# The last two experts of a mixture-of-experts layer share one return product, and their weights are loaded in another order

**Profile.** How to read it: one execution, slowest core, us unless ns; L and a number is a source line. 1 busy time by engine, 2 the same in 40 slices (tenths; PEclk the granted TensorE clock), 3 DMA queues, 4 the chain that set the end, 5 groups by cost and what they waited for, 6 DMA issues and landing times.

```text
span 1436.6 us, 20588 instructions
## 1 busy us (share of the span) xinstructions
PE 1336.5 (93%) x8365; PEld 663.5 (46%) x8366; DVE 495.3 (34%) x1055; ACT 189.9 (13%) x407; POOL 101.9 (7%) x150
## 2 busy tenths in 40 slices
PE   6998879899999989999999999999999999999995
PEld 6887867687778523332333233333333333233231
DVE  3455556424551413232323223224222322233224
ACT  3221113323410300000000000000000000000001
POOL 1002032330000000000000000000000000000000
PEclk9999989899999999999999999999999999999998
DMA  6333248184488899999999999999999999999993
GB/s 213 118 93 91 64 108 269 41 276 146 150 215 341 337 431 429 431 430 431 431 431 431 431 431 432 430 430 431 431 429 433 430 432 431 431 432 430 431 431 133
DMA packets 94195, 479.94 MB, mean 334 GB/s; under 512 B 12740, under 2 KB 61110, under 8 KB 69176
## 3 DMA queue, kind: packets, MB, share of 16 engines
q1 hardware_dynamic: 85832, 452.00, 77.7%
q0 software_dynamic: 7600, 25.45, 4.9%
q10 hardware_dynamic: 704, 1.63, 0.3%
HBM read 478.60 MB, written 8.56 MB: 339 GB/s over the span
## 4 chain that ended last, share of the span: by engine, by line
DMA 33%; PE 32%; DVE 1%; issue 1%; ACT 0%; SPq 0%; DVEq 0%; ACTq 0%
DMA ring<-in_w_up 33%; PE bank L2430 18%; PE bank L2451 7%; PE bank L2405 2%; PE bank L2444 1%; PE bank L2417 1%; DVE x L2268 1%; PE bank L2387 1%; PE bank L2036 0%; PE bank L2022 0%; PE bank L2393 0%; DVE ring L2356 0%; PE bank L2043 0%; DVE x L2365 0%; PE bank L2014 0%
## 5 line engine op out<-in xcount | busy, mean ns | idle before, releaser
L2430 PE MATMUL bank<-ring,ex_work 128*64 128x512 f32 x2048 | 464.9, 603 | 24.4 <-DMA ring<-in_w_up 24.4
L2430 PEld LDWEIGHTS bank<-ring,ex_work 128*64 128x64 f32 x2048 | 140.9, 138 | 333.9 <-issue 274.3
L2451 PE MATMUL bank<-ring,ex_work 128*64 128x512 f32 x1024 | 233.6, 610 | 0.0
L2279 DVE TENSOR_SCALAR ex_work<-bank 128x512 f32<-128x512 f32 x32 | 22.1, 691 | 401.6 <-PE bank L2430 401.6
L2268 DVE TENSOR_TENSOR x<-bank,x 128x512 f32<-128x512 f32 (+1 forms) x192 | 117.2, 670 | 101.5 <-PE bank L2405 101.5
L2451 PEld LDWEIGHTS bank<-ring,ex_work 128*64 128x64 f32 x1024 | 72.2, 140 | 159.1 <-issue 159.1
L2405 PE MATMUL bank<-ex_work,ex_back 64*128 64x512 f32 x384 | 91.1, 606 | 1.5 <-ACT ex_work L2199 1.5
L558 PE MATMUL bank<-hT,w_group 128*128 128x264 f32 (+1 forms) x400 | 90.1, 387 | 0.0
L558 PEld LDWEIGHTS bank<-hT,w_group 128*128 128x128 f32 (+1 forms) x400 | 74.3, 186 | 14.7 <-issue 0.7
L2161 POOL DMA_INDIRECT ex_work<-scratch_h,ex_si x31 | 31.7, 1022 | 603.1 <-PE bank L2387 602.3
L2193 ACT ACTIVATE ex_work<-ex_work 128x512 f32<-128x512 f32 x32 | 20.1, 629 | 382.0 <-DVE ex_work L2279 382.0
(11 more groups left out here) (485 smaller groups left out, 1180.8 us busy)
## 6 DMA issues: line engine op xcount, KB each, us to landing
ring<-in_w_up SPq DMA_DIRECT2D x128, 2048.0 KB, 24.1
ring<-in_w_down SPq DMA_DIRECT2D x64, 2048.0 KB, 26.8
w_group<-in_w_in SPq DMA_DIRECT2D x12, 1024.0 KB, 5.3
w_cmp<-in_w_in SPq DMA_DIRECT2D x8, 1024.0 KB, 8.7
sel_rows<-in_w_out SPq DMA_DIRECT2D x8, 512.0 KB, 7.3
out_win_s<-in_state_win_kv POOLq DMA_DIRECT2D x1, 4088.0 KB, 28.9
x<-in_x_prompt SPq DMA_DIRECT2D x4, 512.0 KB, 4.9
win_rows<-in_state_win_kv SPq DMA_DIRECT2D x4, 512.0 KB, 4.9
```

What stands on the lines that cost most here:

```text
L2430: mm = mmul(banks[n // 2][lo:lo + SLOTS, :], B["xT"][:, k % 4, SLOTS * (k // 4):SLOTS * (k // 4) + SLOTS], slot_of(k)[:, 512 * n:512 * n + ...
L2451: mm = mmul(banks[4][SLOTS * n:SLOTS * n + SLOTS, :], B["hT"][:, k % 4, SLOTS * (k // 4):SLOTS * (k // 4) + SLOTS], slot_of(8 + 4 * half + ...
```

**Timings so far.**

| | before |
|---|---|
| time, median of 3 | 1438.75 us |
| profiled execution, its own time | 1438.51 us |
| its span | 1436.6 us |
| TensorE (PE) busy | 1336.5 us, 93% of the span |
| VectorE (DVE) busy | 495.3 us, 34% |
| granted TensorE clock, mean | 0.974 of full speed |
| last expert: bias of its down product, 4 matmuls | 1.07 us, from 1411.98 us |
| last expert: second half of the transposes of h, 4 matmuls | 0.74 us, from 1410.55 us |

**Reference program.**

```python
def clamped_swiglu(u):
    glu = jnp.minimum(u[..., :D_FF], SWIGLU_LIMIT)
    lin = jnp.clip(u[..., D_FF:], -SWIGLU_LIMIT, SWIGLU_LIMIT)
    return glu * jax.nn.sigmoid(SWIGLU_ALPHA * glu) * (lin + 1.0)
...
    def expert_chunk(args):
        xc, e = args
        return clamped_swiglu(xc @ w_up[e] + b_up[e]) @ w_down[e] + b_down[e]
    ys = lax.map(expert_chunk, (xs, chunk_e)).reshape(slots, D_MODEL)
    out = jax.ops.segment_sum(ys * slot_w[:, None], slot_tok, num_segments=n + 1)[:n]
    return out.reshape(shp)
...
    return x + moe_ffn(rms_norm(x, norm_ffn), w_router, b_router, w_up, b_up, w_down, b_down)
```

**Modification.** For the last two experts (30 and 31) the upper weights of 31 are loaded ahead of the lower weights of 30, and TensorE runs up(30), return(29), the transposes, up(31), down(30) with the transposes of 31 inside, down(31), and one return for both. The down products put expert 30 on partitions 0 to 63 and expert 31 on partitions 64 to 127, the left columns of the result in bank 4 and the right ones in bank 2; so a return matmul takes all 128 rows. The last 2 MB of lower weights are loaded in two pieces. ScalarE copies each column half of the rows when it is done; `last_hT` and `last_y` use buffers that are free by then.

```diff
--- before.py
+++ after.py
@@ -1810,7 +1810,7 @@
             B["x0"] = work[:, 7]
             B["rows"] = work[:, 0:6].rearrange("p (a b) c -> p a (b c)", a=3)
             for n in ("up_used", "down_used", "x_in", "x_turned", "xT_ready", "up_done", "g_ready", "sig_ready", "h_ready",
-                      "h_turned", "hT_ready", "down_done", "y_ready", "tw_read", "back_ready", "comb", "added", "u_read", "idx", "pick_up", "pick_down", "bias_in", "rows_stored", "table_read"):
+                      "h_turned", "hT_ready", "down_done", "y_ready", "tw_read", "back_ready", "comb", "added", "u_read", "idx", "pick_up", "pick_down", "bias_in", "rows_stored", "table_read", "last_left", "last_piece"):
                 S[n] = sem("ex_" + n)
 
         def route(st):
@@ -2072,6 +2072,8 @@
             early_banks = ((2, 7), (2, 4), (0, 2), (0, 3), (1, 5), (1, 6))
             late_banks = ((2, 4), (2, 2), (0, 3), (0, 5), (1, 0), (1, 1))
             LATE = 16
+            last_banks = ((0, 3), (1, 5), (2, 0), (0, 1), (1, 6), (2, 7))
+            last_hT, last_y = B["xT"], (B["y"], B["g"])
             linear_ok = sem("ex_linear_ready")
             root_in = sb(st, "root_table", [P, 1])
             names = ("w", "x_in", "x_turned", "xT", "up", "g", "lin", "sig", "l", "h", "h_turned", "hT", "down", "y_ready", "comb", "idx", "pick", "tw", "back", "added")
@@ -2123,10 +2125,20 @@
                                          ).then_inc(ring_in[slot], 16)
 
                     up(1, True)
-                    with sp.Fori(1, NEXP // 2) as pair:
+                    with sp.Fori(1, NEXP // 2 - 1) as pair:
                         for half in range(2):
                             up(2 * pair + half, True)
                             down(2 * pair + half, half, True)
+                    up(NEXP - 2, True)
+                    up(NEXP - 1, True)
+                    down(NEXP - 2, 0, True)
+                    sp.wait_ge(S["down_used"], NEXP - 2)
+                    sp.dma_start(pairs[6][:], a["w_down"][0][NEXP - 1, 0:512, :].rearrange("(p b c) n -> p b (c n)", b=2, c=2)).then_inc(ring_in[12], 16)
+                    sp.wait_ge(S["down_done"], NEXP - 2)
+                    pieces = a["w_down"][0][NEXP - 1, 512:1024, :].rearrange("(p b c) n -> p b (c n)", b=2, c=2)
+                    sp.dma_start(pairs[7][:, 0, :], pieces[:, 0, :]).then_inc(ring_in[14], 16)
+                    sp.dma_start(pairs[7][:, 1, :], pieces[:, 1, :]).then_inc(S["last_piece"], 16)
+
                     def further(c, e, first):
                         if not first:
                             sp.wait_ge(down_done, c)
@@ -2208,13 +2220,20 @@
                         rows(e - 1, True)
                     turned_h(LATE - 1)
                     rows(LATE - 1, True)
-                    with act.Fori(LATE, NEXP - 1) as e:
+                    with act.Fori(LATE, NEXP - 2) as e:
                         sigmoid(e)
                         turned_h(e)
                         rows(e, True)
+                    sigmoid(NEXP - 2)
+                    turned_h(NEXP - 2)
                     sigmoid(NEXP - 1)
-                    turned_h(NEXP - 1)
-                    rows(NEXP - 1, True)
+                    act.wait_ge(S["h_turned"], NEXP)
+                    nc.scalar.activation(last_hT[:].rearrange("p a b -> p (a b)"), banks[7][:], ACT.Copy).then_inc(S["hT_ready"], 1)
+                    act.wait_ge(S["comb"], 3 * (NEXP - 2))
+                    act.wait_ge(S["last_left"], 1)
+                    nc.scalar.activation(last_y[0][:], banks[4][:], ACT.Copy).then_inc(S["y_ready"], 1)
+                    act.wait_ge(S["down_done"], NEXP)
+                    nc.scalar.activation(last_y[1][:], banks[2][:], ACT.Copy).then_inc(S["y_ready"], 1)
 
                     copy = lambda dst, bank: nc.scalar.activation(dst, bank[:], ACT.Copy)
 
@@ -2274,7 +2293,7 @@
                         dve.wait_ge(S["down_done"], e)
                         nc.vector.tensor_copy(B["pick_down"][:], B["pick"][:, bass.ds(e, 1)].to_broadcast([2 * NEXP, SLOTS])).then_inc(S["pick_down"], 1)
 
-                    def tile(e):
+                    def tile(e, more=True):
                         dve.wait_ge(S["up_done"], e + 1)
                         nc.vector.tensor_scalar(g[:], banks[0][:], 7.0, None, ALU.min).then_inc(S["g_ready"], 1)
                         nc.vector.tensor_scalar(lin[:], banks[1][:], 7.0, -7.0, ALU.min, ALU.max).then_inc(S["u_read"], 1)
@@ -2284,7 +2303,22 @@
                         dve.wait_ge(linear_ok, e + 1)
                         dve.wait_ge(S["sig_ready"], e + 1)
                         nc.vector.tensor_tensor(h[:], lin[:], B["sig"][:], ALU.mult).then_inc(S["h_ready"], 1)
-                        pick_upper(e + 1)
+                        if more:
+                            pick_upper(e + 1)
+
+                    def back_of_two(e):
+                        for i, hs in enumerate((slice(0, SLOTS), slice(SLOTS, 2 * SLOTS))):
+                            nc.vector.tensor_copy(B["tw"][hs, :], slot_tw[hs, e + i, :]).then_inc(S["tw_read"], 1)
+                        dve.wait_ge(S["tw_read"], e + 2)
+                        nc.vector.tensor_scalar(B["back"][:], B["iota"][:], B["tw"][:, 0:1], B["tw"][:, 1:2], ALU.is_equal, ALU.mult).then_inc(S["back_ready"], 1)
+
+                    def adds_of_two(e):
+                        dve.wait_ge(S["added"], 6 * e)
+                        for i, (t, bank) in enumerate(last_banks):
+                            n = TILES[t][1]
+                            dve.wait_ge(S["comb"], 3 * e + i + 1)
+                            dst = x[0:n, t, 512 * (i // 3):512 * (i // 3) + 512]
+                            nc.vector.tensor_tensor(dst, banks[bank][0:n, :], dst, ALU.add).then_inc(S["added"], 1)
 
                     back(0)
                     dve.wait_ge(S["rows_stored"], 48)
@@ -2306,19 +2340,21 @@
                         pick_lower(e)
                     adds(LATE - 2, True, late_banks)
                     back(LATE - 1)
-                    with dve.Fori(LATE, NEXP - 1) as e:
+                    with dve.Fori(LATE, NEXP - 2) as e:
                         pick_lower(e)
                         tile(e)
                         gained_x(e + 1)
                         adds(e - 1, True, late_banks)
                         back(e)
-                    pick_lower(NEXP - 1)
-                    tile(NEXP - 1)
-                    adds(NEXP - 2, True, late_banks)
-                    back(NEXP - 1)
+                    pick_lower(NEXP - 2)
+                    tile(NEXP - 2)
+                    gained_x(NEXP - 1)
+                    adds(NEXP - 3, True, late_banks)
+                    back_of_two(NEXP - 2)
+                    tile(NEXP - 1, False)
                     more_tiles = more_of(dve)
-                    adds(NEXP - 1, True, late_banks)
-                    dve.wait_ge(S["added"], 6 * NEXP)
+                    adds_of_two(NEXP - 2)
+                    dve.wait_ge(S["added"], 6 * (NEXP - 1))
 
                     def further(c, e, first):
                         if not first:
@@ -2454,6 +2490,42 @@
                                 mm.then_inc(S["down_used"], 1)
                         mm.then_inc(S["down_done"], 1)
 
+                    def down_of_two(e):
+                        pe.wait_ge(S["hT_ready"], e + 1)
+                        pe.wait_ge(S["y_ready"], e)
+                        pe.wait_ge(S["pick_down"], e + 1)
+                        for i, (hT, pick) in enumerate(((B["hT"], B["pick_down"]), (last_hT, B["pick_up"]))):
+                            out = lambda n: banks[(4, 2)[n]][SLOTS * i:SLOTS * i + SLOTS, :]
+                            for n in range(2):
+                                mmul(out(n), pick[0:NEXP, :], B["bias"][0:NEXP, 2 * FF + 512 * n:2 * FF + 512 * n + 512], start=True, stop=False)
+                            if i:
+                                pe.wait_ge(S["hT_ready"], e + 2)
+                            for j in range(2):
+                                if i == 0 and j:
+                                    turn_h(e + 1)
+                                pe.wait_ge(ring_in[8 + 4 * i + 2 * j], 8 * NEXP)
+                                last = i and j
+                                order = [(c, n) for c in range(4) for n in range(2)]
+                                if last:
+                                    order = [(c, n) for c in range(2) for n in range(2)] + [(c, n) for n in range(2) for c in range(2, 4)]
+                                for c, n in order:
+                                    if last and (c, n) == (2, 0):
+                                        pe.wait_ge(S["last_piece"], 16)
+                                    k = 4 * j + c
+                                    mm = mmul(out(n), hT[:, k % 4, SLOTS * (k // 4):SLOTS * (k // 4) + SLOTS],
```

(32 more changed lines are left out.)

**Effect.** The edit cost 1.2% of the run time.

| | before | after |
|---|---|---|
| time, median | 1438.94 us (4 runs, 1438.04 to 1440.23) | 1456.43 us (4 runs, 1454.55 to 1456.88) |
| span of the profiled execution | 1436.6 us | 1454.3 us |
| TensorE busy | 1336.5 us | 1353.3 us |

The changed kernel is slower: ratio 1.0118, 95% interval 1.0101 to 1.0136, or 17.5 us by the medians.

A forecast was written before the change was run, and what follows sets the result against it. From the last upper product on, TensorE and the additions were taken to set the end. The last addition coming 12.5 us later, plus a likely clock drop (1.7 us, weighed to 1.3), gave 1452.5 us, range 1448.5 to 1456.5.

The forecast's parts named there:

- Direction and mechanism: Down products of experts 30 and 31: same-64-partition matmuls run one behind another, 0.43 us each; chance of slower 0.89.
- The clock: Dense stretch at the end: one more drop likely, like the one of 0.59 for 4.2 us, some 1.7 us lost.
- the width of the shapes: Down products: 512 columns in 0.22 us against 264 full-width in 0.225 us, so alternating partition halves run two at a time.
- The down products and their biases: Experts 30 and 31: each down product 13.7 us and its bias 1.7; from 1400.7, with the transpose, ending near 1432.2.
- The one return: After the last down product: 12 matmuls on all 128 rows, 5.1 us instead of 2.85; last addition ends near 1438.2.
- The additions of expert 29: Before expert 31's up product: it needs the additions begun at 1382.02 us to be over, so it starts at 1385.7.
- The loads: Expert weights: the last are in before 1413 us, so the loads stay hidden at the end.
- 12.5 us forecast at full clock: End of the kernel: last addition near 1438.2 instead of 1425.7 us, from slower down products, biases and return.

The follow-up runs named there:

- the last experiment: Kernel before, with all eight left-half products ahead of all eight right-half ones in the down products of experts 30 and 31; 1449.18 us, ratio 1.0080.

**Why the prediction was right, and where it was short.**

The prediction was 1452.5 us with a range of 1448.5 to 1456.5; 1456.43 us came out, 0.07 us inside its upper edge, and two of the four runs (1456.56 and 1456.88 us) lay above it. Direction and mechanism hold. The clock was sized too small, and that the median still falls inside the range is partly luck.

**The main cause.** The changed kernel stacks experts 30 and 31 on the two halves of the partitions, so both column halves of one expert's down product are written to the same 64 partitions, one matmul after another. In these traces TensorE ran two such 64-column matmuls at a time only when they wrote different halves: the 32 matmuls of the kernel before in the earlier trace rows start in 16 pairs, at most 0.01 us apart within a pair and 0.43 us from pair to pair, the 32 of expert 31 in the changed kernel one by one, 0.43 us apart (0.48 us for the first step in both). In the changed kernel the two down products take 28.1 us for 64 matmul instructions, 0.43 us each, where the kernel before needed 0.22 us each (7.09 us for 32). With the two experts' matmuls in turn, and nothing else changed but the wait that this needs, the 64 took 15.65 us (some 14.0 without a clock drop of 3.4 us) and the kernel 1443.97 us instead of 1456.43 (3.8 instead of 17.5 us over the kernel before, each beside its own runs of it). The reverse held in the kernel before: with all left-half products ahead of the right-half ones in the last two experts, a down product took 12.29 us instead of 7.09 and the kernel 1449.18 us against 1438.55. This is shown from both sides.

The prediction drew it from the width of the shapes: 264 columns in 0.225 us over the full array, 512 columns in 0.22 us for the alternating 64-column ones, hence two at once. That is an estimate which takes the time of a full-width matmul as growing with its columns, and none of its rows has one of 512; by 0.225 us for 264 such a one takes 0.44 us. The changed kernel has them: its 12 full-width return matmuls of 512 columns take 5.42 us and start 0.43 us apart after a first step of 0.53. That it takes different halves of the partitions was the author's reading of one order of the matmuls; the weight loads (in pairs every 0.43 us with alternating halves, singly without) and the experiments show it.

**The down products and their biases.** Forecast 13.7 us each plus 1.7 us of bias, 31.5 us with the transposes; 32.3 us measured (1405.64 to 1437.93). Right.

**The one return.** Forecast 5.1 us instead of 2.85, because it uses all 128 rows in place of alternating halves; 5.42 us measured. So one return product in place of two saves TensorE almost nothing: two of the old kind take 5.7 us, and only one of those was at the end of the path.

**The additions of expert 29.** Forecast: the up product of expert 31 has to wait for them, to 1385.7 on the old time scale. The trace has a wait of 3.94 us that these additions end (L2287, at 1387.58). Right. With each expert's column halves put back on the two halves of the partitions, and the new order of loads and products kept, the kernel took 1441.03 us, ratio 1.0011 to before (0.9997 to 1.0025): the order by itself brings no gain that can be seen.

**The loads.** Forecast hidden, and they were: from 1414 us no weights move, and the down product of expert 31 began at 1424.05 without a wait.

**The clock, the step that was short.** The prediction counted one more drop like that of the kernel before (granted clock 0.59 over 4.2 us, 1.7 us lost), weighed down to 1.3 us. In the trace the granted clock was 0.50 for 6.5 us at the start of expert 31's up product, right after TensorE had stood 3.94 us; the up product and its bias took 3.0 us more than at full clock. The forecast's reason was off too: it put the drop to the length of the dense stretch, but the drop came at its very start, and TensorE then worked without a gap from 1394.5 to 1443.3 us and the granted clock was 1.00 all that time. Measured to the last addition, 12.5 us forecast at full clock, 3.0 for the clock, 0.8 for the down products and 0.15 for return and additions make 16.5 us, and 1.85 us were in the trace before the change acts, together 18.3 of the 18.4 us between the two traces; the end of the kernel gave 0.7 us back. The 1.85 us are taken for scatter, as they are there at 391 us, in an untouched stage, and 24 runs of the kernel before reached from 1435.09 to 1444.59 us. The medians, 17.5 us apart, cannot say how much of such scatter is in them.

Why the drop is longer here (6.5 us) than with the new order and the column halves in their old places (about 3.3 us at half rate) stays open: TensorE stood 3.94 us ahead of it in both. The kernel with the two experts' matmuls in turn shows the longer one again (granted clock 0.51 over 6.6 us from 1388.00, after a wait of 3.94 us too). One trace of each is too little to name a cause.

**What to carry to other kernels.**

Where a matmul uses only 64 of TensorE's columns, count its time by the order in which the halves follow one another, not by the number of instructions: here two in different halves in turn took 0.43 us, and one took as long where a half followed itself (7.09 against 13.95 us for 32). Halves of the rows overlapped as well when they alternated (12 return matmuls in 2.85 us, their starts in pairs 0.43 us apart); a run of matmuls in one half of the rows was not measured. Before packing two results into one wide product, check what the new layout does to the products that fill it; here 12 wide return matmuls at 0.43 us cost nearly as much as 24 half ones at 0.22 us, and the price was 14 us in the products ahead of them. If the packed layout is wanted, alternate the two experts inside the loop; here even that kernel took 1443.97 us, 1.0039 times the kernel before (1.0019 to 1.0058).

**What the runs showed of the hardware.**

- TensorE overlapped matmuls of different halves over a distance of about four instructions, as the trace of the last experiment is read here. With 16 instructions in one half and then 16 in the other, a down product took 12.29 us; strict turns with an overlap of one instruction would, by estimate, be 31 steps of 0.43 us, 13.3 us. Its trace has twelve starts alone, four pairs and twelve alone. With matmuls of one half 0.43 us apart, as its single starts are behind a first step of 0.48, the four pairs join the last four of the first half with the first four of the second, and the first of the second half starts ahead of three that come before it in the program. With changes after every eight instructions it was about 8.9 us at full clock, with strict turns an estimated 12.4. By this reading the matmuls of the last product did not all start in the order of the program. The trace gives starts, but not which half each belongs to.
- The bank makes no difference here. Alternating halves gave 0.22 us per instruction within one bank (a down product before, 7.09 us for 32) and when the bank changed with every second product as well (an up product, 13.95 us for 64). Matmuls in one half gave 0.43 us per instruction with the banks in turn (the changed kernel) and within one bank (one half first, then the other; its single starts).
- One kernel's runs spread by 9.5 us (1435.09 to 1444.59 over 24 runs); the first four of before, within 2.2 us, gave no hint of that.
